# Token lists of the expert units: one-hot tiles summed by TensorE and a dense write, in place of eight indirect writes

## What was changed

The list in DRAM becomes 36 lines of 128 numbers, 512 bytes each: one for each small unit and two for each large one. VectorE makes two one-hot tiles for each of the eight columns of pairs (`mark`): one with the token's number in the column of its line, one with a 1 at its place in the line. TensorE multiplies and sums them in eight products (`make_lists`), behind `first_unit` and ahead of the first unit; VectorE casts the result to integers (`take_lists`), and GpSimd writes the 36 lines with one DMA (`write_lists`). The index loads of `fetch` take their addresses by lines. The constants grow by 37 columns.

```diff
--- before.py
+++ after.py
@@ -36,7 +36,8 @@
 UNITS_MAX = (N_EXP, (2 * T + (N_EXP - 1) * (UNIT_ROWS[1] - 1)) // UNIT_ROWS[1])
 FIRST_ROW = (0, UNITS_MAX[0] * UNIT_ROWS[0])
 ROWS_MAX = (FIRST_ROW[1] + UNITS_MAX[1] * UNIT_ROWS[1] + P - 1) // P * P
-LISTED = ROWS_MAX + 2 * P
+LINES = UNITS_MAX[0] + 2 * (UNITS_MAX[1] + 1)
+LISTED = LINES * P
 LEVELS = 7
 NEG = -1.0e30
 TAKEN = -3.0e38
@@ -55,7 +56,7 @@
 def const_layout():
     widths = [("ident", P), ("before", P), ("ones", P), ("causal", P), ("swap_ret", P), ("swap_a", P),
               ("swap_i", P), ("freq", 4), ("levels", (LEVELS + 1) * P), ("restart", T),
-              ("iota16", 16), ("token", TT), ("eye8", P), ("roped", 1), ("column", P), ("decay", 4 * T)]
+              ("iota16", 16), ("token", TT), ("eye8", P), ("roped", 1), ("column", P), ("lines", LINES + 1), ("decay", 4 * T)]
     at, out = 0, {}
     for name, w in widths:
         out[name] = (at, w)
@@ -120,6 +121,9 @@
     put("token", i[:, None] + P * np.arange(TT)[None, :])
     put("roped", (i[:, None] % 64 < 16))
     put("column", np.broadcast_to(i, (P, P)))
+    starts = [u * UNIT_ROWS[0] for u in range(UNITS_MAX[0])]
+    starts += [FIRST_ROW[1] + u * UNIT_ROWS[1] + s * P for u in range(UNITS_MAX[1] + 1) for s in range(2)]
+    put("lines", np.broadcast_to(np.array(starts + [1.0e6]), (P, LINES + 1)))
     return c
 
 
@@ -1621,7 +1625,8 @@
         S = self.S
         self.own, self.gates_in, self.gates_e, self.chosen, self.placed, self.ids, self.routed, self.picked = (
             S.sig("o_" + x) for x in ("own", "gates_in", "gates_e", "chosen", "placed", "ids", "routed", "picked"))
-        self.scattered = S.sig("o_scattered", pool_dma=True)
+        self.marked, self.summed, self.listed = (S.sig("o_" + x) for x in ("marked", "summed", "listed"))
+        self.written = S.sig("o_written", pool_dma=True)
         self.n_own = 0
         self.lg = S.sb("router_lg", [P, TT, N_EXP], F32, st)
         self.top = S.sb("router_top", [P, TT, 8], F32, st)
@@ -1643,7 +1648,13 @@
         self.row = S.sb("router_row", [P, TT, 2], F32, st)
         self.past = S.sb("router_past", [P, 2, 16, N_EXP], F32, st)
         self.owner = S.sb("router_owner", [P, 2, 16], F32, st)
-        self.token_i = S.sb("router_token", [P, TT], I32, st)
+        self.past_line = S.sb("router_past_line", [P, 2 * TT, LINES + 1], F32, st)
+        self.in_line = S.sb("router_in_line", [P, 2 * TT, LINES], F32, st)
+        self.line_start = S.sb("router_line_start", [P, 2 * TT, LINES], F32, st)
+        self.line_token = S.sb("router_line_token", [P, 2 * TT, LINES], F32, st)
+        self.within = S.sb("router_within", [P, 2 * TT, 1], F32, st)
+        self.at_place = S.sb("router_at_place", [P, 2 * TT, P], F32, st)
+        self.lists = S.sb("router_lists", [LINES, P], I32, st)
         self.here = S.sb("router_here", [P, TT, P], F32, st)
 
     def count(self, pe):
@@ -1664,18 +1675,48 @@
                                             start=(t == 0), stop=(t == TT - 1))
             last.then_inc(done.sem, 1)
 
+    def make_lists(self, pe):
+        pe.wait_ge(self.marked.sem, self.marked.at(2))
+        for n in range(2 * TT):
+            last = self.S.nc.tensor.matmul(self.S.ps[1][0:LINES, 0:P], self.line_token[:, n, :], self.at_place[:, n, :],
+                                           start=(n == 0), stop=(n == 2 * TT - 1))
+        last.then_inc(self.summed.sem, 1)
+
+    def mark(self, dve, o):
+        S, nc, own = self.S, self.S.nc, self.own
+        starts = S.const("lines")
+        rows = self.row[:, :, :].rearrange("p t c -> p (t c)").unsqueeze(2)
+        past, inside = self.past_line, self.in_line
+        nc.vector.tensor_tensor(past[:, :, :], rows.broadcast_to([P, 2 * TT, LINES + 1]),
+                                starts.unsqueeze(1).broadcast_to([P, 2 * TT, LINES + 1]), ALU.is_ge).then_inc(own.sem, o.up())
+        dve.wait_ge(own.sem, o.value())
+        nc.vector.tensor_tensor(inside[:, :, :], past[:, :, 0:LINES], past[:, :, 1:LINES + 1], ALU.subtract).then_inc(own.sem, o.up())
+        dve.wait_ge(own.sem, o.value())
+        nc.vector.tensor_tensor(self.line_start[:, :, :], inside[:, :, :],
+                                starts[:, 0:LINES].unsqueeze(1).broadcast_to([P, 2 * TT, LINES]), ALU.mult).then_inc(own.sem, o.up())
+        nc.vector.tensor_tensor(self.line_token[:, :, :].rearrange("p (t c) l -> p t (c l)", c=2),
+                                inside[:, :, :].rearrange("p (t c) l -> p t (c l)", c=2),
+                                S.const("token").unsqueeze(2).broadcast_to([P, TT, 2 * LINES]), ALU.mult).then_inc(self.marked.sem, 1)
+        dve.wait_ge(own.sem, o.value())
+        nc.vector.tensor_reduce(self.within[:, :, 0], self.line_start[:, :, :], AX.X, ALU.add).then_inc(own.sem, o.up())
+        dve.wait_ge(own.sem, o.value())
+        nc.vector.tensor_tensor(self.within[:, :, :], rows, self.within[:, :, :], ALU.subtract).then_inc(own.sem, o.up())
+        dve.wait_ge(own.sem, o.value())
+        nc.vector.tensor_tensor(self.at_place[:, :, :], S.const("column").unsqueeze(1).broadcast_to([P, 2 * TT, P]),
+                                self.within[:, :, :].broadcast_to([P, 2 * TT, P]), ALU.is_equal).then_inc(self.marked.sem, 1)
+
+    def take_lists(self, dve):
+        dve.wait_ge(self.summed.sem, self.summed.at(1))
+        self.S.nc.vector.tensor_copy(self.lists[:, :], self.S.ps[1][0:LINES, 0:P]).then_inc(self.listed.sem, 1)
+
     def weigh(self, act):
         act.wait_ge(self.gates_in.sem, self.gates_in.at(1))
         self.S.nc.scalar.activation(self.e2[:, :, :], self.e2[:, :, :], ACT.Exp).then_inc(self.gates_e.sem, 1)
 
-    def scatter(self, pool):
-        pool.wait_ge(self.ids.sem, self.ids.at(2))
-        for t in range(TT):
-            for c in range(2):
-                pool.indirect_dma_start(
-                    out=self.R.token_of_row, out_offset=bass.IndirectOffsetOnAxis(ap=self.R.row[:, t, c:c + 1], axis=0),
-                    in_=self.token_i[:, t:t + 1], in_offset=None).then_inc(self.scattered.sem, 16)
-        pool.wait_ge(self.scattered.sem, self.scattered.at(16 * 2 * TT))
+    def write_lists(self, pool):
+        pool.wait_ge(self.listed.sem, self.listed.at(1))
+        pool.dma_start(self.R.token_of_row.rearrange("(l p) o -> l (p o)", p=P), self.lists[:, :]).then_inc(self.written.sem, 16)
+        pool.wait_ge(self.written.sem, self.written.at(16))
 
     def route(self, dve):
         S, R, nc, ps, own = self.S, self.R, self.S.nc, self.S.ps, self.own
@@ -1700,7 +1741,6 @@
                                     top_f[:, :, c:c + 1].broadcast_to([P, TT, 8]), ALU.is_equal).then_inc(own.sem, o.up())
         dve.wait_ge(own.sem, o.value())
         nc.vector.tensor_tensor(both[:, :, :], hot[:, :, 0, :], hot[:, :, 1, :], ALU.add).then_inc(self.chosen.sem, 1)
-        nc.vector.tensor_copy(self.token_i[:, :], S.const("token")).then_inc(self.ids.sem, 1)
         dve.wait_ge(self.placed.sem, self.placed.at(1))
         tiles = self.upto_tile
         nc.vector.tensor_copy(tiles[:, :, :], ps[5][:, 0:TT * N_EXP].rearrange("p (t e) -> p t e", t=TT)).then_inc(own.sem, o.up())
@@ -1762,6 +1802,7 @@
         for t in range(TT):
             nc.vector.scalar_tensor_tensor(self.here[:, t, :], column, self.row[:, t, 1:2], self.here[:, t, :], ALU.is_equal,
                                            ALU.add).then_inc(self.picked.sem, 1)
+        self.mark(dve, o)
         nc.vector.tensor_copy(R.row[:, :, :], self.row[:, :, :]).then_inc(self.ids.sem, 1)
         dve.wait_ge(self.gates_e.sem, self.gates_e.at(1))
         nc.vector.tensor_scalar(self.total[:, :, :], e2[:, :, :], 1.0, None, ALU.add).then_inc(own.sem, o.up())
@@ -1773,7 +1814,7 @@
 
     def close(self):
         for s, n in ((self.got, 16), (self.logits, TT), (self.own, self.n_own), (self.gates_in, 1), (self.gates_e, 1), (self.chosen, 1),
-                     (self.placed, 1), (self.scattered, 32 * TT), (self.ids, 2), (self.routed, 2), (self.picked, TT)):
+                     (self.placed, 1), (self.written, 16), (self.ids, 1), (self.marked, 2), (self.summed, 1), (self.listed, 1), (self.routed, 2), (self.picked, TT)):
             s.base += n
 
 
@@ -1784,6 +1825,7 @@
         self.S, self.R = S, R
         self.unfetched = 1 if size == 0 else 0
         self.rows, self.row0 = UNIT_ROWS[size], FIRST_ROW[size]
+        self.line0 = (0, UNITS_MAX[0])[size]
         self.subs = [(r0, min(P, self.rows - r0)) for r0 in range(0, self.rows, P)]
         self.bank0 = (2, 4)[size]
         n = len(self.subs)
@@ -1811,7 +1853,7 @@
         pool.wait_ge(self.turned.sem, self.turned.at(2 * n_subs * u))
         settle(pool, S.sig("passed_pool"))
         for s, (r0, n) in enumerate(self.subs):
-            pool.dma_start(self.index[0:n, s:s + 1], R.token_of_row[bass.ds(u * self.rows + self.row0 + r0, n), :]).then_inc(self.indexed.sem, 16)
```

(6 more changed lines are left out.)

## The computation

```python
def moe_swiglu(h, w_router, w_gate, w_up, w_down):
    b, t, d = h.shape
    xt = h.reshape(b * t, d)
    logits = (xt @ w_router).astype(jnp.float32)
    top_logits, top_idx = lax.top_k(logits, TOP_K)
    gates = jax.nn.softmax(top_logits, axis=-1)
    flat_e = top_idx.reshape(-1)
    order = jnp.argsort(flat_e)
    group_sizes = jnp.bincount(flat_e, length=N_EXPERTS).astype(jnp.int32)
    xs = xt[order // TOP_K]
    hid = (jax.nn.silu(lax.ragged_dot(xs, w_gate, group_sizes))
           * lax.ragged_dot(xs, w_up, group_sizes))
    ys = lax.ragged_dot(hid, w_down, group_sizes)
    y = jnp.zeros_like(ys).at[order].set(ys).reshape(b * t, TOP_K, d)
    out = jnp.einsum('nk,nkd->nd', gates.astype(y.dtype), y)
    return out.reshape(b, t, d)
```

## Where the time went without the edit

| | |
|---|---|
| time, median of 3 runs | 4326.87 us (4323.57 to 4329.72) |
| the profiled execution's own time | 4325.21 us |
| its span in the profile | 4323.4 us |
| TensorE busy | 3779.5 us, 87% |
| VectorE busy | 1707.9 us, 40% |
| ScalarE busy | 639.9 us, 15% |
| GpSimd busy | 1098.0 us, 25% |
| DMA | 1092.59 MB, mean 253 GB/s |

### Profiler output for the unedited kernel

One profiled execution on the slowest core, in us unless ns is written; L12 is line 12 of the kernel. 1 busy time (PEld: TensorE's weight loads), 2 busy tenths in 40 slices (PEclk: granted clock), 3 DMA queues, 4 the chain that ended last, 5 costly groups with the idle time before them and its releaser, 6 DMA issues. The chain is left out here.

```text
span 4323.4 us, 45826 instructions
## 1 busy us (share of the span) xinstructions
PE 3779.5 (87%) x17243; PEld 2523.2 (58%) x17250; DVE 1707.9 (40%) x3694; ACT 639.9 (15%) x1578; POOL 1098.0 (25%) x1162
## 2 busy tenths in 40 slices
PE   7989999999978999999999997999776676766666
PEld 3455777744747888888999995465332222222222
DVE  2051231013730000000010104748778877877655
ACT  1121000013520000000000003143311111011011
POOL 0010000001500000000000000003577777777775
PEclk9999999999989999999999998989888888888888
DMA  3143675330019889888777764025999999999998
GB/s 112 51 166 118 233 253 190 102 136 0 20 59 269 306 293 311 306 308 295 260 256 251 255 233 140 25 101 205 351 411 401 420 419 413 418 417 415 418 417 354
DMA packets 548040, 1092.59 MB, mean 253 GB/s; under 512 B 37513, under 2 KB 335894, under 8 KB 547782
## 3 DMA queue, kind: packets, MB, share of 16 engines
q1 hardware_dynamic: 394714, 539.66, 36.9%
q0 software_dynamic: 150768, 546.25, 31.3%
q10 hardware_dynamic: 2428, 5.03, 0.3%
HBM read 1069.55 MB, written 21.30 MB: 252 GB/s over the span
## 5 line engine op out<-in xcount | busy, mean ns | idle before, releaser
L3280 PE MATMUL banks<-peer_ring,consts 128*128 128x512 f32 x1512 | 845.9, 719 | 366.0 <-DMA peer_ring<-in_peer_v_dram,peer_expert 366.0
L3280 PEld LDWEIGHTS banks<-peer_ring,consts 128*128 128x128 f32 x1512 | 338.6, 231 | 865.8 <-DMA peer_ring<-in_peer_v_dram,peer_expert 458.0
L3479 DVE SCALAR_TENSOR_TENSOR peer_ring<-peer_ring,banks 128x1024 f32<-128x1024 f32 x512 | 594.3, 1218 | 249.5 <-DMA peer_ring<-in_peer_u_dram,peer_expert 248.2
L3181 POOL DMA_INDIRECT peer_ring<-in_peer_u_dram,peer_expert x512 | 484.6, 946 | 526.1 <-POOLq L2806 345.1
L3181 POOL DMA_INDIRECT peer_ring<-in_peer_v_dram,peer_expert x512 | 489.5, 956 | 177.4 <-issue 144.1
L2028 DVE TENSOR_TENSOR experts_hid<-experts_gs,banks 128x128 f32<-128x128 f32 (+1 forms) x224 | 66.7, 298 | 1178.7 <-ACT experts_gs L1998 1178.7
L1905 PEld LDWEIGHTS banks<-rows_xt,experts_wg 128*128 128x128 f32 x3584 | 447.5, 192 | 46.6 <-issue 46.4
L1905 PE MATMUL banks<-rows_xt,experts_wg 128*128 128x128 f32 (+1 forms) x3584 | 463.2, 283 | 12.7 <-DMA experts_wu<-in_moe_w_up_dram 9.6
L1905 PE MATMUL banks<-rows_xt,experts_wu 128*128 128x128 f32 (+1 forms) x3584 | 461.5, 282 | 0.0
L1905 PEld LDWEIGHTS banks<-rows_xt,experts_wu 128*128 128x128 f32 x3584 | 441.5, 192 | 0.0
L406 PE MATMUL banks<-xT,proj_w 128*128 128x512 f32 (+1 forms) x672 | 296.8, 599 | 5.6 <-PEq L3624 3.9
(11 more groups left out here) (527 smaller groups left out, 3821.7 us busy)
## 6 DMA issues: line engine op xcount, KB each, us to landing
experts_wg<-in_moe_w_gate_dram SPq DMA_DIRECT2D x112, 1024.0 KB, 5.2
experts_wu<-in_moe_w_up_dram SPq DMA_DIRECT2D x112, 1024.0 KB, 7.7
experts_wd<-in_moe_w_down_dram SPq DMA_DIRECT2D x112, 1024.0 KB, 8.1
ada_w<-in_w_ada_dram SPq DMA_DIRECT2D x12, 2048.0 KB, 8.0
ffn_wg<-in_ffn_w_gate_dram SPq DMA_DIRECT2D x22, 1024.0 KB, 7.9
ffn_wu<-in_ffn_w_up_dram SPq DMA_DIRECT2D x22, 1024.0 KB, 10.5
ffn_wd<-in_ffn_w_down_dram SPq DMA_DIRECT2D x22, 1024.0 KB, 11.8
y_rows<-blank SPq DMA_DIRECT2D x1, 12288.0 KB, 41.4
```

The costliest lines, as they stand in the source:

```text
L3181: pool.indirect_dma_start(out=ring[:, slot_of(kind, n, b), :], out_offset=None, in_=tables[kind == "value"], in_offset=bass.IndirectOffset ...
L3280: last = nc.tensor.matmul(ps[bank + hf][:, :], diag[:, n % 2 * B + b, :], ring[:, slot_of("value", n, b), hf * 512:(hf + 1) * 512], start= ...
L3479: nc.vector.scalar_tensor_tensor(row, row, 1.0, rows_at, ALU.mult, ALU.mult, accum_out=acts[:, t % 2, at:at + 1]).then_inc(dotted[q].sem, 1)
```

## Measured

Change in run time: +0.42%.

| | before | with the change |
|---|---|---|
| time, median | 4327.08 us (6 runs) | 4345.59 us (4337.77 to 4347.07, 6 runs) |
| ratio | | 1.0042, 95% interval 1.0031 to 1.0053 |
| span of the profiled execution | 4323.4 us | 4343.3 us |

The change costs 18.5 us, 0.4% of the time. In the stage where it acts it gained time; the loss lies some 1,700 us later, in a stage that it does not mention.

The account below looks back on a forecast made before the run. TensorE was taken to set the pace at the first expert unit, fed by weight transfers. Wait 9.6 plus restart 2.1 minus list products 0.8 gave about 11 us less: 4316 us, range 4310 to 4323.

Parts of the forecast that it names:

- The wait for the second group's weights goes: First expert unit: TensorE's idle 9.58 us before the second group of 256 hidden columns disappears.
- Its time of arrival: Second group's first 5.2 MB of weights: 17.5 us at 300 GB/s, asked for at 1295.5, there by about 1315.
- The eight indirect writes slow the weights: First expert unit: 1024 four-byte packets, 13.9 us per write to land, cause the drop from 327 to 112 GB/s.
- The forecast's rival, that the requests themselves make the slump: Six 1 MB weight requests at once keep the rate low; about 4328 us; no own chance, 0.28 for same time.
- The slow restart goes: Second group's first eight products, 3.78 us against 1.95 us a little later: about 2.1 us saved.
- TensorE's eight list products cost 0.8 us: Ahead of the first unit: eight more products, at most 1.95 us, of which 1.14 us fill a gap.
- VectorE's operations fit in its idle time: Before the first placing: seven more operations, under 5.2 us, fit into 6.03 us of idle time.
- About 11 us less in sum: Whole kernel: 9.6 + 2.1 - 0.8 us saved, all at the start of the first expert unit.
- Nothing else changes: Rest of the kernel: an unwritten assumption; the prediction has no term for other stages or moved addresses.
- The forecast's strongest way to a slower time: First expert unit: weight requests keep the slump, only added work counts, about 4328 us; chance of slower 0.04, same 0.28.

## Looking back

### Why the prediction was wrong: the sum held, but it was the sum of one stage

The main cause of the slower time is the address of a buffer. The change adds 37 columns to the constants, which lie ahead of almost every other tile of SBUF, and so moves the gather ring of the last stage from byte 133376, a multiple of 256, to 133504, which is none. The 131,072 rows of 4096 bytes that are gathered into the ring then move at 405 GB/s in place of 414, and that stage is bound by them. With 128 unused bytes put ahead of the ring of the changed kernel, so that it begins on a multiple of 256 again, the time fell from 4345.59 to 4315.56 us, by 30.0 us, or by 28.3 us when each is compared with the kernel before in its own set of runs. With the ring and the tiles behind it moved by 128 bytes in the kernel before, and nothing else done, the time rose from 4325.39 to 4352.47 us, by 27.1 us. The two agree.

Point by point:

- **The wait for the second group's weights goes (9.6 us forecast).** Right. It was 9.58 us in the trace before and is 0 with the change. But the forecast took it from one execution: in two other executions with the old lists it was 5.85 and 7.14 us. Its time of arrival had a slip: 17.5 us from 1295.5 us end at 1313, not at 1315, and with the change the first request came at 1298.96 us. There was room for both, as the second group began at 1321.85 us.
- **The eight indirect writes slow the weights.** Borne out, but not as it was pictured. Without the writes the same weight requests, six tiles of 1 MB in a row, ran at 381 GB/s (1305 to 1310 us), 352 (1310 to 1315) and 210 (1315 to 1320, when six tiles were nearly in). With them it was 96, 118 and 148 GB/s in the same windows, and 112 between 1320 and 1325. The forecast's rival, that the requests themselves make the slump, fell. But the forecast had 1024 packets of four bytes fill the time, and the trace shows only 256 packets of the writes' queue between 1300 and 1320 us, with 0.6 to 2.4% of the engines' time in each 5 us, and none between 1320 and 1325. The weights' own packets took that time: 142 of them 106.3% of it from 1305 to 1310. How the writes stretch them is open, and whether it is their size or that they are indirect was not tried.
- **The slow restart goes (2.1 us).** Right: after 9.58 us of idle time TensorE's granted clock was at the lower level (0.50, that is 1.2 GHz); the first eight products took 3.78 us and the next eight 2.25. With no idle time each eight take 1.95 us, which is 2.1 us less in sum.
- **TensorE's eight list products cost 0.8 us.** They took 1.94 us, as priced, and filled the gap of 1.14 us, so they did cost 0.8 us. It doesn't show in the total, because the one-hot products ahead of them took 9.26 us in place of 10.09. From the start of the first unit's one-hot products to the first product of the unit there were 11.23 us before (1296.67 to 1307.90) and 11.06 us after (1300.11 to 1311.17). The granted clock left 0.50 some 3.9 us after their start, against 5.7 us before (estimates from the mean clock of two stretches: 0.74 from 1303 to 1305 us now, 0.67 from 1301 to 1303 before). The forecast had no term for that, and why the clock rose sooner is open.
- **VectorE's operations fit in its idle time.** Right: the seven operations ran from 1299.97 to 1303.60 us, 3.6 us where the forecast allowed up to 5.2, and 1.67 us of the idle time before the first placing were left.
- **About 11 us less in sum.** From the start of the one-hot products to the first product of the third group it was 44.8 us before (1296.67 to 1341.51) and is 32.3 us now (1300.11 to 1332.43): 12.5 us less. Here the long wait of the one trace helped: the two executions with the old lists and a moved ring took 41.0 and 41.7 us for the same way, against which the change gains 8.7 and 9.4 us. Over the whole kernel, with the ring put back on its multiple of 256, the change gives 9.8 us, 4315.56 us in all. That lies close to the 4316 us of the forecast in part by luck, as some 3 us were lost in an earlier stage (below).
- **Nothing else changes.** This was not even written down, and it is the step that failed. The growth of the constants by 37 columns was in the diff, in one line, and was given no price; it cost 27 to 30 us, about three times what the rest gained. The forecast's strongest way to a slower time, 4328 us, was looked for in the stage of the change: that was the wrong place, and the price was far too small.

The Trainium skill, "DMA: Bandwidth & Descriptors", section "How a descriptor splits into AXI transactions", says that a descriptor that starts on a multiple of 256 bytes is split into transactions of 256 bytes, and that one that does not has its first transaction begin at the boundary below, where the bytes ahead of its start are fetched and not used, but still cost. That is said of fetching; what moved here is where the rows are written in SBUF. The traces agree in direction: fewer rows in the same full time. They differ in size. Counted in that section's beats of 32 bytes, a row of 4096 bytes takes 128 beats on the boundary, 129 at 32 bytes off and 132 at 128 bytes off (my estimate from that page), 0.8% and 3.1% more; measured were 27.1 us more at 128 bytes off and 31.4 us more at 32, in both cases 405 GB/s against 414, 2.2%. An extra piece per row at a fixed price would fit both totals, but not the single packets. Of the gathers' packets of 4096 bytes between 3200 and 4200 us, 99% took 159 ns on the boundary; off it 40% still did at 128 bytes and 26% at 32 bytes, and most of the others took 160 to 172 ns. What makes the rows slower is open.

The forecast also had no term for what comes before its stage. The changed kernel reaches the one-hot products 3.4 us later than the kernel before (1300.11 against 1296.67), and with the ring put back it is 2.5 us (1299.13), while the two kernels with the old lists and a moved ring are there at 1296.84 and 1296.61. It is lost far ahead of that, between the request that clears the token list and the next request for weights: 94.25 us before (220.28 to 314.53), 97.87 us with the change (219.50 to 317.37). It is time of TensorE's clock. The same window before and with the change (busy times, clock, DMA share, GB/s):

```profile
312.00:316.00 4.00, 1.65 (x8) 1.09 (x8) 0.34 (x1) 2.01 (x3) 0.00 (x0) 0.98 0.10 8
```
```profile
312.00:316.00 4.00, 4.00 (x13) 2.88 (x13) 0.00 (x0) 0.35 (x1) 0.00 (x0) 0.50 0.00 0
```

TensorE's products there took 0.79 us each at the granted clock of 0.50, and 0.48 to 0.49 us before, at 0.98. The kernel with the new lists and the ring put back has 0.50 in this window too, the one with the old lists and the ring 32 bytes off has 0.98. Why the clock was granted differently, where the change does no work of its own, is not settled.

### What to carry to other kernels

Read a diff for what it does to the addresses, and not only for what it computes. A constant, a tile or a pad ahead of a buffer moves the buffer, and a stage that is bound by DMA far away can pay for it. Where one stage keeps all the DMA engines full with long rows, print the byte address of its destination in the built program and put it on a multiple of 256 explicitly; here 128 unused bytes were worth 28 to 30 us. Whether the experts' weight tiles, which begin off such a multiple in every kernel here, would gain by it was not tried. And when a local gain does not show up in the total, compare the start of the same instruction in both traces along the span: the last stage's first long piece (2972.09 against 2980.61 us) and the two ends (4343.3 against 4323.4) say which stage lost the time.

### What the runs showed of the hardware that was not expected

- Gathers of rows of 4096 bytes into SBUF ran at 414 to 415 GB/s with the destination on a multiple of 256 bytes, and at 405 GB/s with it 32 or 128 bytes above one, with the DMA share at 1.02 in all of them. The share doesn't show the loss; packets and GB/s of the same window do.
- Eight indirect writes of 128 numbers of four bytes (13.9 us each to land) came with a rate of 96 to 148 GB/s for the 1 MB weight tiles between 1305 and 1325 us, though their own packets took 0.6 to 2.4% of the engines' time in each 5 us in which they had any. The same lists as one write of 36 rows of 512 bytes, issued at 1311.87 us, landed in 6.0 us, and the weights beside it moved at 352 GB/s (1310 to 1315) and 210 (1315 to 1320, as the last of six tiles came in).
